# Memory projections between the rows of the v branch, scores over ten units, and other homes for pieces and weights

### What does this kernel compute?

```python
mk_p = (mem_prompt @ w_mem_k).reshape(bp, N_MEM, M_HEADS, M_HEAD_DIM)
mv_p = (mem_prompt @ w_mem_v).reshape(bp, N_MEM, M_HEADS, M_HEAD_DIM)
...
h = x @ p['w_in']
gates = sigmoid(h[..., :OFF_AU]).reshape(B, T, N_BRANCH, D_MODEL)
u = gelu(h[..., OFF_AU:OFF_AV])
va = gelu(h[..., OFF_AV:OFF_RQ]).reshape(B, T, A_GROUPS, A_GROUP_DIM)
va = _standardize(va) * p['sgu_ln_g'] + p['sgu_ln_b']
ya = _spatial_gate(u, va, p['sgu_w'], p['sgu_b']) @ p['w_proj_a']
...
yb = (silu(h[..., OFF_RG:OFF_MQ]) * o) @ p['w_proj_b']
qm = h[..., OFF_MQ:].reshape(B, T, M_HEADS, M_HEAD_DIM)
yc = _mem_attend(qm, mem_k, mem_v).reshape(B, T, M_WIDTH) @ p['w_proj_c']
merged = gates[:, :, 0] * ya + gates[:, :, 1] * yb + gates[:, :, 2] * yc
x1 = _standardize(ALPHA * x + merged @ p['w_out']) * p['ln1_g'] + p['ln1_b']
f = (silu(x1 @ p['w_ffn_gate']) * (x1 @ p['w_ffn_up'])) @ p['w_ffn_down']
y = _standardize(ALPHA * x1 + f) * p['ln2_g'] + p['ln2_b']
```

### Which lines change?

The first three memory products stand behind the v rows 4, 6 and 8, the fourth behind them; ScalarE and VectorE take them over between their own rows, and GpSimd asks for the weights of j = 2 and 3 inside its loop over the rows. All query weights are asked for after the last v row. The query units run in another order, with the sixteen scores divided over the last ten, and values are loaded at other points. The gate pieces have scattered homes, are loaded in another order, and the first six wait only for the last gated row of branch A. Output weights, residual blocks and feed-forward buffers have other addresses; the residual blocks are asked for in the same order, but one instead of two ahead of the gain table.

```diff
+        piece_at = [(47344, 46832, 45808, 46320, 44272, 44784, 47856, 38128, 38640, 45296),
+                    tuple(39152 + 512 * i for i in range(10))]
+        slots = [bf(a, 512).rearrange("p (k n) -> p k n", k=8) for half in piece_at for a in half]
-        slots = [bf(38128 + i * 512, 512).rearrange("p (k n) -> p k n", k=8) for i in range(NSLOT)]
+        piece_order = (4, 5, 0, 6, 7, 8, 1, 2, 9, 3)
...
-        WO = [bf(a, 4096).rearrange("p (k n) -> p k n", k=16) for a in (38128, 42224, 46320, 23792)]
-        xres = [f32(a, 512) for a in (50928, 51440, 50416)]
+        WO = [bf(a, 4096).rearrange("p (k n) -> p k n", k=16) for a in (44272, 38128, 48368, 23792)]
+        xres = [f32(a, 512) for a in (52464, 43248, 43760)]
...
-        q_units = [(c, 2) for c in range(8)] + [(c, gi) for c in range(8) for gi in (0, 1)]
+        mem_at = {4: 0, 6: 1, 8: 2}
+        q_units = [(c, gi) for c in range(3) for gi in (2, 0, 1)] + [(c, 2) for c in range(3, 8)]
+        q_units += [(c, gi) for c in range(3, 8) for gi in (0, 1)]
+        sb_of = {14 + x: list(range(16 * x // 10, 16 * (x + 1) // 10)) for x in range(10)}
...
     # TensorE, in the loop over the v rows
+                if i in mem_at:
+                    if mem_at[i] == 0:
+                        t.wait_ge(*mem_in[0])
+                    mem_product(mem_at[i])
+            mem_product(3)
...
-                if x >= 8:
-                    b = x - 8
+                for b in sb_of.get(x, ()):
...
     # ScalarE, in the loop over the v rows
+                if i in mem_at:
+                    if mem_at[i] == 0:
+                        a.wait_ge(*tall_out[0])
+                    mem_rows(mem_at[i])
...
     # VectorE, in the loop over the v rows; mem_rows(2), (3) follow the loop
+                if i - 1 in mem_at and mem_at[i - 1] < 2:
+                    mem_rows(mem_at[i - 1])
...
     # GpSimd
+            def mem_load(j):
+                g.wait_ge(*c_pe["mkv", j - 2, 1])
+                g.dma_start(out=wkp[j % 2], in_=w_mem[j]).then_inc(*wkp_in[j % 2](j))
...
                 if i:
                     rows_bias(i - 1)
+                if i == 5:
+                    mem_load(2)
+                if i == 7:
+                    mem_load(3)
             g.wait_ge(*va_mm[NOWN, 1])
-            for c in range(4):
+            for c in range(8):
                 g.dma_start(out=wq[c], in_=w_mq[c]).then_inc(*wq_in[c](c))
             rows_bias(NOWN)
-            for j in range(2, 4):
-                g.wait_ge(*c_pe["mkv", j - 2, 1])
-                g.dma_start(out=wkp[j % 2], in_=w_mem[j]).then_inc(*wkp_in[j % 2](j))
-            for c in range(4, 8):
-                g.dma_start(out=wq[c], in_=w_mq[c]).then_inc(*wq_in[c](c))
...
-            for c in range(8):
-                for b in (2 * c + 4, 2 * c + 5):
-                    if b < 16:
-                        keys(b)
-                if c < 5:
-                    values(c)
+            for c in range(3):
+                values(c)
+            for x in range(14, 24):
+                for b in sb_of[x]:
+                    if b + 4 < 16:
+                        keys(b + 4)
+                if x in (15, 17):
+                    values(3 + (x - 15) // 2)
...
-            g.wait_ge(*c_pe["pv", 15])
-            g.wait_ge(*c_pe["c", NOWN - 1, 1])
             g.wait_ge(*a_dve["a", 7, 2])
             whose = {q: name for name, qs in m_groups for q in qs}
             for m in range(16):
-                for q in range(10):
+                for q in piece_order:
+                    if m == 0 and q == 1:
+                        g.wait_ge(*c_pe["pv", 15])
+                        g.wait_ge(*c_pe["c", NOWN - 1, 1])
...
     # SyncE, residual blocks
             for x, (i, n) in enumerate(o_blocks):
-                if x == 2:
+                if x == 1:
                     s.wait_ge(*m_pe["c", 15, 2])
                     s.dma_start(out=LNT, in_=vec_ln[0:1, 0:4096].partition_broadcast(128)).then_inc(*ln_in("o"))
                     s.wait_ge(*m_dve["m", 15, 2])
```

More of the change, by code:

```diff
@@ L228, in build_program @@
         LNT = f32(19696, 4096)
-        WO = [bf(a, 4096).rearrange("p (k n) -> p k n", k=16) for a in (38128, 42224, 46320, 23792)]
-        xres = [f32(a, 512) for a in (50928, 51440, 50416)]
+        WO = [bf(a, 4096).rearrange("p (k n) -> p k n", k=16) for a in (44272, 38128, 48368, 23792)]
+        xres = [f32(a, 512) for a in (52464, 43248, 43760)]
         lst = [f32(528 + i * 32, 32) for i in range(NT)]
-        x1b = [bf(27888, 1024), bf(52016, 1024)]
+        x1b = [bf(27888, 1024), bf(42224, 1024)]
         GC = 11
         NG = 44 // GC
-        wgu = [bf(38128 + i * 1024, 1024).rearrange("p (k n) -> p k n", k=16) for i in range(6)]
-        hT = bf(44272, 6336).rearrange("p (k n) -> p k n", k=GC)
-        sgt = [f32(50608 + i * 512, 512) for i in range(3)]
+        wgu = [bf(44272 + i * 1024, 1024).rearrange("p (k n) -> p k n", k=16) for i in range(6)]
+        hT = [bf(a, 576) for a in [38128 + i * 576 for i in range(10)] + [50416]]
+        sgt = [f32(50992 + i * 512, 512) for i in range(3)]
         def down(a, n):
             return bf(a, n * 256).rearrange("p (k n) -> p k n", k=n)
-        wd = [(down(23792, 9), down(26096, 2)), (down(26608, 9), down(52144, 2)),
+        wd = [(down(23792, 9), down(26096, 2)), (down(26608, 9), down(52528, 2)),
               (down(28912, 9), down(31216, 2)), (down(31728, 9), down(34032, 2))]
@@ L445, in pe_program, with mem_product @@
                     x.then_inc(*ds_mm(*it))
+            def mem_product(j):
+                t.wait_ge(*wkp_in[j % 2][j])
+                for mt in range(2):
+                    p = ring.take(t, "mkv", (j, mt), (c_dve, ("kv", j, mt)))
+                    for k in range(16):
+                        x = t.matmul(p, memT[:, k, mt * 128:(mt + 1) * 128], wkp[j % 2][:, k, :], start=k == 0, stop=k == 15)
+                    x.then_inc(*c_pe("mkv", j, mt))
             t.wait_ge(*wv_in[1])
@@ L641, in pe_program @@
                     for k in range(GC):
-                        x = t.matmul(p, hT[:, k, i * 128:(i + 1) * 128], wd[ws][k // 9][:, k % 9, :], start=k == 0, stop=k == GC - 1)
+                        x = t.matmul(p, hT[k][:, i * 128:(i + 1) * 128], wd[ws][k // 9][:, k % 9, :], start=k == 0, stop=k == GC - 1)
                     x.then_inc(*f_pe("d", g, n, i))
@@ L721, in act_program, with mem_rows @@
                          bank("bgT", *it).bitcast(BF16)[:, 0:256].rearrange("p (j d) -> p j d", j=2)).then_inc(*bT_act(*it))
+            def mem_rows(j):
+                for mt in range(2):
+                    a.wait_ge(*c_pe["mkv", j, mt])
+                    if j >= 2 and mt == 0:
+                        a.wait_ge(*mst_out[j % 2][j - 2])
+                    copy(mst[j % 2][:, mt, :], bank("mkv", j, mt)).then_inc(*c_act("ms", j, mt))
             for i in range(NT):
@@ L728, in act_program @@
                     a.activation(vg[i % 3][:, n * 512:(n + 1) * 512], bank("va", i, n), AF.Gelu_apprx_tanh).then_inc(*va_act("g", i, n))
+                if i in mem_at:
+                    if mem_at[i] == 0:
+                        a.wait_ge(*tall_out[0])
+                    mem_rows(mem_at[i])
             a.wait_ge(*a_pool["vb", NOWN])
             copy(vlb[NOWN], vg[NOWN % 3]).then_inc(*va_act("vb", NOWN))
[L732 to L738, removed]
+            mem_rows(3)
             for mt in range(2):
@@ L935, in dve_program, with mem_rows @@
                                            ALU.mult, ALU.add).then_inc(*b_dve("s0", h, bp))
+            def mem_rows(j):
+                if j == 0:
+                    v.wait_ge(*a_dve["wsb"])
+                for mt in range(2):
+                    v.wait_ge(*c_act["ms", j, mt])
+                    v.tensor_copy((kb if j < 2 else vp)[:, mt, (j % 2) * 512:(j % 2 + 1) * 512], bank("mkv", j, mt)).then_inc(*c_dve("kv", j, mt))
             def norm_rows(i):
@@ L969, in dve_program @@
             norm_rows(NOWN)
-            v.wait_ge(*a_dve["wsb"])
             v.wait_ge(*a_pool["vb", NOWN])
[L974 to L977, removed]
+            for j in range(2, 4):
+                mem_rows(j)
             v.wait_ge(*cvs_out[0])
@@ L1138, in dve_program @@
                     v.wait_ge(*f_pe["u", c, gi])
-                    v.tensor_tensor(hT[:, c % GC, o:o + n], sgt[(g * GC * 3 + x) % 3][:, 0:n], bank("fu", c, gi)[:, 0:n],
+                    v.tensor_tensor(hT[c % GC][:, o:o + n], sgt[(g * GC * 3 + x) % 3][:, 0:n], bank("fu", c, gi)[:, 0:n],
                                     ALU.mult).then_inc(*f_dve("h", c, gi))
```

### What does the profiler show before the change?

The page is one execution under the profiler, slowest core; times in us unless marked ns, Lnnn a source line. Parts: engine busy times, 40 slices in busy tenths (PEclk is TensorE's granted clock), DMA queues, the critical chain, the costliest instruction groups (busy, mean ns, idle before and its releaser), DMA issues.

```text
span 3023.7 us, 44631 instructions; the slowest of 8 cores (2997.2 to 3023.7 us)
## 1 busy us (share of the span) xinstructions
PE 2720.2 (90%) x16268; PEld 1455.8 (48%) x16496; DVE 935.5 (31%) x2157; ACT 506.1 (17%) x1039; POOL 417.0 (14%) x501
## 2 busy tenths in 40 slices
PE   5997899998959749999999987889999999999995
PEld 3654565554434435545555543345445445545542
DVE  2435555555612422222222215411211121121137
ACT  1212222232112421111111103400000000000002
POOL 1002211121410011111111002300000000000005
PEclk9998999999979979999999998899999999999997
DMA  9694544454497453344444372252353153253323
GB/s 155 88 152 120 123 116 120 108 118 112 85 181 130 91 84 56 66 69 70 70 70 70 63 152 75 74 99 52 60 94 66 31 109 64 40 99 67 65 39 125
DMA packets 85233, 274.20 MB, mean 91 GB/s; under 512 B 7712, under 2 KB 26144, under 8 KB 74912
## 3 DMA queue, kind: packets, MB, share of 16 engines
q0 software_dynamic: 69072, 205.64, 40.3%
q1 hardware_dynamic: 15952, 65.71, 6.3%
HBM read 447.05 MB, written 29.88 MB: 158 GB/s over the span
## 4 chain that ended last, share of the span: by engine, by line
PE 75%; DMA 9%; DVE 6%; issue 4%; ACT 2%; POOL 2%; DVEq 0%; another core or an unknown queue 0%; POOLq 0%; ACTq 0%; SPq 0%
PE ps L633 22%; PE ps L592 21%; PE ps L642 11%; PE ps L421 6%; PE ps L368 6%; PE ps L391 2%; DMA arena<-x_own 2%; DMA arena<-w_mem 1%; PE ps L544 1%; DMA arena<-ckT 1%; PE ps L481 1%; DMA arena<-sgu_wT 1%; POOL arena L1200 1%; DMA arena<-state 1%; ACT arena L648 1%
## 5 line engine op out<-in xcount | busy, mean ns | idle before, releaser
L633 PE MATMUL ps<-arena 128*128 128x512 bf16 (+1 forms) x4145 | 687.6, 326 | 12.2 <-DMA arena<-w_gu 6.6
L592 PE MATMUL ps<-arena 128*128 128x512 bf16 (+1 forms) x3792 | 625.5, 325 | 24.4 <-DMA arena<-w_mix 21.3
L633 PEld LDWEIGHTS ps<-arena 128*128 128x128 bf16 x4224 | 355.6, 98 | 344.4 <-issue 14.5
L592 PEld LDWEIGHTS ps<-arena 128*128 128x128 bf16 x3840 | 322.5, 98 | 327.4 <-issue 26.2
L642 PE MATMUL ps<-arena 128*128 128x512 bf16 x1552 | 340.7, 379 | 1.7
L421 PE MATMUL ps<-arena 128*128 128x512 bf16 x1104 | 258.5, 384 | 20.2 <-ACT arena L691 17.5
L1139 DVE TENSOR_TENSOR arena<-arena,ps 128x512 bf16<-128x512 f32 x132 | 73.1, 554 | 619.6 <-PE ps L633 608.4
L642 PEld LDWEIGHTS ps<-arena 128*128 128x128 bf16 x1584 | 154.8, 98 | 185.9
L828 ACT ACTIVATE arena<-ps 128x512 f32<-128x512 f32 x132 | 64.6, 490 | 871.2 <-PE ps L633 871.2
L368 PE MATMUL ps<-arena 128*128 128x384 bf16 x1024 | 177.6, 331 | 33.7 <-DMA arena<-w_ret 33.7
L421 PEld LDWEIGHTS ps<-arena 128*128 128x128 bf16 x1152 | 113.8, 99 | 142.1 <-issue 24.1
(11 more groups left out here) (153 smaller groups left out, 2141.5 us busy)
## 6 DMA issues: line engine op xcount, KB each, us to landing
arena<-w_gu POOLq DMA_DIRECT2D x88, 512.0 KB, 8.2
arena<-w_mix POOLq DMA_DIRECT2D x160, 256.0 KB, 8.5
arena<-w_ret POOLq DMA_DIRECT2D x8, 3072.0 KB, 25.7
arena<-w_fd POOLq DMA_DIRECT2D x16, 1152.0 KB, 10.3
arena<-state SPq DMA_DIRECT2D x16, 1024.0 KB, 5.4
st_s<-arena SPq DMA_DIRECT2D x16, 1024.0 KB, 8.8
arena<-w_ret POOLq DMA_DIRECT2D x8, 1536.0 KB, 15.7
arena<-w_mem POOLq DMA_DIRECT2D x4, 2048.0 KB, 36.8
```

Source lines behind the costliest of these rows:

```text
L592: x = t.matmul(over(p, gi) if src is xT else p[:, 0:n], w[:, k % 8, :], toks(src, k, gi), start=k == 0, stop=k == nk - 1)
L633: x = t.matmul(p[:, 0:n], wgu[(2 * c + q) % 6][:, k, :], mT[:, k, o:o + n], start=k == 0, stop=k == 15)
```

### What were the times without the change?

| | before |
|---|---|
| median of 3 runs | 3031.72 us (3026.24 to 3204.08) |
| profiled execution | 3025.41 us, span of the slowest core 3023.7 us |
| TensorE busy | 2720.2 us, 90% of the span |
| VectorE, ScalarE, GpSimd busy | 935.5, 506.1, 417.0 us |
| DMA moved | 274.20 MB, mean 91 GB/s |
| chain that ended last | PE 75%, DMA 9%, DVE 6%, issue 4%, ACT 2%, POOL 2% |
| memory weight, issue to landing | 4 loads of 2048 KB, median 36.8 us |
| gate piece, issue to landing | 160 loads of 256 KB, median 8.5 us |

### What was expected?

The prediction took the kernel, where the change acts, to be bound by TensorE waiting for transfers. It summed 3027 - 22 - 12 + 2, written as 2991 us, and predicted 2992 us, range 2974 to 3013 us.

### Faster or slower?

Run time went down by 0.51%.

The changed kernel takes 3015.48 us (median of 7 runs, lowest 3013.33) against 3031.72 us before: a ratio of 0.9949, 95% interval 0.9937 to 0.9960. It is faster by about 15 us. Some executions of either kernel ran with a lower clock granted to the cores of one die; they are left out of every ratio and of the times given for the experiments, but not of the two medians in this paragraph.

What follows compares the result with a forecast made beforehand.

Steps and rivals of the forecast that it cites:

- the 22 us: After the v branch: asking for the third and fourth memory weights during it gains 22 us of the full stretch.
- the full stretch: From 827 to 966 us, around the third weight's wait: DMA engines 0.97 busy, at 169 and 165 GB/s.
- some 35 us of free transfer time: In the 72 us ahead of the full stretch, DMA engines are 0.51 busy, leaving some 35 us free.
- a wait of 9 us for the fourth weight: After the v branch: the fourth memory weight lands late, and TensorE stands perhaps 9 us before its product.
- The mix, 12 us: Before the mix: six of ten first gate pieces asked for at about 1080 instead of 1104.53 us, gaining 12 us.
- 9 us for the four pieces left to load: At the mix: four gate pieces, 1 MB, remain, a wait of about 9 us instead of 21.27.
- The output stage, 2 us lost: In the output stage: one residual block more queues behind the gain table, costing 2 us.
- The spread of the scores, 0: Sample scores over ten units, behind three values loads: only shifts waits inside a stretch set by bytes, 0 us.
- The way to slower: Products among v rows hold up banks and loads, no stretch gain; later residual block costs about 22 us: some 3037 us.

### Why was the prediction right in kind and wrong in size?

The forecast was 2992 us, from three terms: 22 us gained where the memory weights are loaded, 12 us gained at the mix, 2 us lost in the output stage, taken from 3027 us; as written these make 2995 us, not the 2991 us of the sum. Measured were 3015.48 us, a ratio of 0.9949 (0.9937 to 0.9960), outside the range of 2974 to 3013 us by 2 us.

**What made the kernel faster** is above all the earlier request of six of the first ten gate pieces. With all ten made to wait for the last attention rows again, all else as changed, the kernel took 0.9991 of the time before (0.9969 to 1.0013), so that no gain clear of noise was left, and TensorE's wait before the mix went from a median over the cores of 10.4 us back to 21.5 us. The rest lies on the way from the first v product to the last score, where the memory products and their weights moved: it became 8.3 us shorter (214.5 to 206.2 us, medians of the eight cores). No run takes back this part alone. With the pieces late it was still there (206.5 us), and a wait before the mix 2.1 us longer and an output stage 2.5 us longer than in the kernel before took most of it.

**The step that failed is the 22 us**: "At 167 GB/s those bytes are 25 us of the full stretch, and as everything up to 966 us hangs on that stretch, I take the larger part of it as gained." It measured 8.3 us. The bytes could be gained only as far as their requests went out while the transfers had free time and nothing else held TensorE behind the products, and neither was so. Of the some 35 us of free transfer time that the prediction counted in the 72 us ahead of the full stretch, the changed kernel used about 11 (the share of the DMA engines rose from 0.51 to 0.66).

- The main cause is a store. The memory rows pass through two staging buffers, and rows of the values may be written into them only when the stores of the key rows have landed. In the kernel before this cost TensorE nothing: on the slowest core the stores landed at about 858 and 878 us, and the copies of the value rows, from 867.95 and 881.55 us, waited for the products themselves. In the changed kernel the key rows are staged by 802 and 818 us, but SyncE issues their stores only at 846.94 us, behind the store of the sample tile's v rows, and the second lands 24.80 us later, among loads. TensorE stood 14.53 us for it ahead of the query units. With these two stores put ahead and nothing else changed, that wait was gone on all cores, the last score ended 7.2 us earlier and the kernel took 0.9928 of the time before (0.9906 to 0.9949); this interval overlaps that of the changed kernel. The prediction named a wait of 9 us for the fourth weight, which came (11.23 us), and did not look at the stores.
- The second cause is the place of the requests. The third weight's buffer was free at 796.9 us; the load went out at 815.61 us, because it stands behind the norm's rows in GpSimd's program, so that the transfers stayed 0.19 busy from 790 to 816 us. With the loads asked for three rows and one row earlier and the stores left as they were, almost nothing was gained (1.2 us on the way to the last score, a ratio of 0.9947): the weights came in time, and the wait for the stores grew to 28.26 us. With both edits the DMA engines were 0.80 busy in the 72 us, the last score ended 13.6 us earlier than in the changed kernel, and the time was 2996.6 us, 0.9900 of that before (0.9882 to 0.9918), clear of the changed kernel's interval. The way to the last score was then 21.9 us shorter than before the change, about the 22 us of the forecast. That it comes so close is partly luck: of the 24.6 us by which the query units began earlier than in the changed kernel, 11 us came back, above all as waits for keys, a loss that no term of the forecast names.

**The mix, 12 us**: right in mechanism and in size for what it names. Asking for six pieces earlier was worth 11.0 us of wait (21.5 to 10.4 us in the median of the cores). Against the kernel before 8.9 us are left, since with the new homes and order, and all pieces late, the wait was 2.1 us longer than the 19.4 us of that kernel; what causes these 2.1 us was not tested. I had counted 9 us for the four pieces left to load, and started from the 21.27 us of the slowest core.

**The output stage, 2 us lost**: the stage became 3.1 us longer (187.6 to 190.7 us), as expected in size, and 1.3 to 3.0 us longer in the five variants of the changed kernel measured above, which all keep its output stage; which transfer does it was not tested.

**The spread of the scores, 0**: with the query order of before the last score ended 3.0 us earlier and the ratio was 0.9935 (0.9915 to 0.9954), overlapping that of the changed kernel. The spread shows no gain, and may cost these 3 us.

**The way to slower**, products that hold up banks among the v rows and a residual block that costs a round of 22 us, did not come: on the slowest core of the changed kernel TensorE ran without a wait from 752.48 us to the end of the third memory product (on the others it waited there for no more than 1.4 us), and the block's transfer in the output stage took 28.79 us, before 31.20 us.

### What carries over to other kernels?

When a product is moved earlier, follow its result to the end: the buffer that it is staged in is free when its store has landed, and the store stands at a place in some engine's program that did not move with it. Free transfer time is worth only what is requested in it, so read off the trace when the buffer of each moved load comes free and what stands ahead of the request in the issuing engine's program. And where two waits follow one another, an edit to the first can measure nothing alone and still be worth something once the second is gone: here the earlier loads brought 1.2 us on the way to the last score alone (a ratio of 0.9947 against 0.9949), and 6.4 us on top of the moved stores.

### What did the runs show of the hardware?

How long the same store takes depends on what else is in flight. The two stores of the key rows (512 KB each) took, from issue to landing on the slowest core of each kernel (least, median and most of the two), first in the kernel before, then in the changed kernel, then in the one with these stores put first:

```profile
DMA to landing us min/median/max: 24.2/33.4/42.7
```

```profile
DMA to landing us min/median/max: 17.7/21.2/24.8
```

```profile
DMA to landing us min/median/max: 2.8/9.0/15.2
```

In the kernel before they were issued at 834 and 835 us, amid the requests for two memory weights and eight query weights, and in the changed kernel at 847 us, among one memory weight and eight query weights. With the stores put first, the first was issued at 801.56 us with hardly anything else in flight and landed after 2.8 us; the second was issued at 817.1 us, behind the third memory weight (asked for at 814.89 us), and took 15.2 us. On three other cores of that kernel the second store was asked for ahead of that weight or at the same time, and there both landed within 4.0 us.

That SyncE has a queue of its own did not spare its stores from GpSimd's loads: 2.8 us alone, 15.2 us beside one memory weight. The Trainium skill, on the page "DMA: Bandwidth & Descriptors", section "Issuing engines are not separate DMA queues", says that transfers started by different engines end up on the same 16 DMA engines and interleave there. This trace agrees, by these two numbers.
